# State space stage of a hybrid decoder step: decays from triangular sums, heads in pairs, inputs turned before they are scaled

## What was changed

The inputs are turned to token layout as they come, and multiplied by `dt` when they are read out of PSUM; the products that spread `dt` to channels go. The step products of one pair of heads are written by VectorE as a masked matrix (`steps`: row s, column j holds the step of s where s comes later than j), and TensorE multiplies it with the inclusive triangle, which gives the difference of the running sums itself, in PSUM, where ScalarE takes the exponential directly; the subtraction on VectorE goes. The loop runs over eight pairs with two buffers instead of 16 heads with three. The products of the two heads of a pair in `y_diag` alternate, into the two halves of the output partitions. The products that spread `d_skip` move into the attention stage before, and the B transposes and the score products move ahead of the spreading of the sums. A load of output weights waits for `dA_full` instead of the last `dtE_full`.

```diff
+                if n == NPAGES + 2:
+                    for c in range(SC):
+                        i = mm(ps[:, 6, c:c + 1], sel[:, c, :], dskip[:], start=True, stop=True)
+                    i.then_inc(ac_full, 1)
...
             for t in range(NT + 1):
                 w = P if t < NT else TS
-                i = tr(ps[0:w, 0, t * HS:(t + 1) * HS], dA_T[:, t * P:t * P + w], HS)
+                tr(ps[0:w, 0, t * HS:(t + 1) * HS], dA_T[:, t * P:t * P + w], HS)
+                i = tr(ps[0:w, 0, P + t * HS:P + (t + 1) * HS], dtT[:, t * P:t * P + w], HS)
             i.then_inc(dA_full, 1)
+            pe.wait_ge(silu_done, 1)
+            for t in range(NT + 1):
+                w = P if t < NT else TS
+                for c in range(SC):
+                    i = tr(ps[0:w, 2 * (t + 1) + c // 4, (c % 4) * P:(c % 4 + 1) * P], xc[:, c, t * P:t * P + w], P)
+                i.then_inc(xdt_full, 1)
             pe.wait_ge(dA_ready, 1)
             for t in range(NT):
-                mm(ps[:, 1, t * HS:(t + 1) * HS], incl[:], dA_tok[:, t, :], start=True, stop=True)
-                mm(ps[0:HS, 2, t * P:(t + 1) * P], dA_tok[:, t, :], incl[:], start=True, stop=True)
-            mm(ps[0:TS, 1, NT * HS:(NT + 1) * HS], incl_s[:], dA_tok[0:TS, NT, :], start=True, stop=True)
-            mm(ps[0:HS, 2, SEQ:T], dA_tok[0:TS, NT, :], incl_s[:], start=True, stop=True)
-
-            mm(ps[:, 3, 0:HS], later[:], dA_tok[:, 0, :], start=True, stop=True)
-            mm(ps[:, 3, HS:2 * HS], later[:], dA_tok[:, 0, :], start=True, stop=False)
-            mm(ps[:, 3, HS:2 * HS], ones[:], dA_tok[:, 1, :], start=False, stop=True)
-            mm(ps[:, 3, 2 * HS:3 * HS], later[:], dA_tok[:, 1, :], start=True, stop=True)
-            mm(ps[0:TS, 3, 3 * HS:4 * HS], later_s[:], dA_tok[0:TS, NT, :], start=True, stop=True)
+                mm(ps[0:HS, 1, t * P:(t + 1) * P], dA_tok[:, t, :], incl[:], start=True, stop=True)
+            mm(ps[0:HS, 1, SEQ:T], dA_tok[0:TS, NT, :], incl_s[:], start=True, stop=True)
+
+            mm(ps[:, 0, 0:HS], later[:], dA_tok[:, 0, :], start=True, stop=True)
+            mm(ps[:, 0, HS:2 * HS], later[:], dA_tok[:, 0, :], start=True, stop=False)
+            mm(ps[:, 0, HS:2 * HS], ones[:], dA_tok[:, 1, :], start=False, stop=True)
+            mm(ps[:, 0, 2 * HS:3 * HS], later[:], dA_tok[:, 1, :], start=True, stop=True)
+            mm(ps[0:TS, 0, 3 * HS:4 * HS], later_s[:], dA_tok[0:TS, NT, :], start=True, stop=True).then_inc(ac_full, 1)
+            pe.wait_ge(xdt_out, 1)
+            for t in range(NT + 1):
+                w = P if t < NT else TS
+                for g in range(G):
+                    i = tr(ps[0:w, 2 + t // 2, (t % 2) * G * NS + g * NS:(t % 2) * G * NS + (g + 1) * NS],
+                           xc[:, SC + g, t * P:t * P + w], P)
+            i.then_inc(B_full, 1)
+            pe.wait_ge(xdt_out, 2)
+            for g in range(G):
+                for t in range(NT + 1):
+                    w = P if t < NT else TS
+                    i = mm(ps[0:w, 4 + g, t * P:t * P + w], xc[:, SC + g, t * P:t * P + w],
+                           xc[:, SC + G + g, t * P:t * P + w], start=True, stop=True)
+            i.then_inc(B_full, 1)
+            pe.wait_ge(xdt_out, 3)
+            pe.wait_ge(ac_out, 1)
             for c in range(SC):
-                i = mm(ps[:, 4, c:c + 1], sel[:, c, :], dskip[:], start=True, stop=True)
-            i.then_inc(ac_full, 1)
-
-            pe.wait_ge(ac_out, 1)
-            pe.wait_ge(ac_exp, 1)
-            for c in range(SC):
-                if c >= 2:
-                    pe.wait_ge(xdt_made, c - 1)
-                mm(ps[:, 4 + c % 2, 0:T], sel[:, c, :], dtT[:], start=True, stop=True).then_inc(dtE_full, 1)
                 if c >= 2:
                     pe.wait_ge(eaE_made, c - 1)
                 mm(ps[:, 6 + c % 2, 0:P + TS], sel[:, c, :], acT[:, P:T], start=True, stop=True).then_inc(acE_full, 1)
 
-            pe.wait_ge(xdt_made, SC)
-            for t in range(NT + 1):
-                w = P if t < NT else TS
-                if t == 2:
-                    pe.wait_ge(xdt_out, 1)
-                for c in range(SC):
-                    i = tr(ps[0:w, 2 * (t % 2) + c // 4, (c % 4) * P:(c % 4 + 1) * P], xdtT[:, c, t * P:t * P + w], P)
-                i.then_inc(xdt_full, 1)
-            pe.wait_ge(eaE_made, SC)
-            for t in range(NT + 1):
-                w = P if t < NT else TS
-                for g in range(G):
-                    i = tr(ps[0:w, 4 + t // 2, (t % 2) * G * NS + g * NS:(t % 2) * G * NS + (g + 1) * NS],
-                           xc[:, SC + g, t * P:t * P + w], P)
-            i.then_inc(B_full, 1)
-            for g in range(G):
-                for t in range(NT + 1):
-                    w = P if t < NT else TS
-                    i = mm(ps[0:w, 6 + g, t * P:t * P + w], xc[:, SC + g, t * P:t * P + w],
-                           xc[:, SC + G + g, t * P:t * P + w], start=True, stop=True)
-            i.then_inc(B_full, 1)
-
-
+
+            pe.wait_ge(ac_exp, 1)
...
-            def sums_to_all(h):
-                if h >= 3:
-                    pe.wait_ge(seg_ready, h - 2)
-                mm(ps[:, (0, 1, 4)[h % 3], 0:T], hb[:, h, :], acT[:], start=True, stop=True).then_inc(bc_full, 1)
-
-            def y_diag(h):
-                c, a = divmod(h, 2)
-                pe.wait_ge(sco_ready, h + 1)
+            def decay_sums(c):
+
+
+                pe.wait_ge(steps_ready, c + 1)
+                if c >= 2:
+                    pe.wait_ge(dec_ready, c - 1)
+                for a in range(2):
+                    bank = 4 * (c % 2) + a
+                    for t in range(NT):
+                        mm(ps[:, bank, t * P:(t + 1) * P], steps[c % 2][:, a, t, :], incl[:], start=True, stop=True)
+                    i = mm(ps[0:TS, bank, SEQ:T], steps_s[c % 2][:, a, :], incl_s[:], start=True, stop=True)
+                i.then_inc(seg_full, 1)
+
+            def y_diag(c):
+                pe.wait_ge(sco_ready, c + 1)
                 if c >= 2:
                     pe.wait_ge(yd_out, c - 1)
                 for t in range(NT + 1):
                     w = P if t < NT else TS
-                    i = mm(ps[a * PD:(a + 1) * PD, 2 + c % 2, t * P:t * P + w], xdt_tok[0:w, t, h * PD:(h + 1) * PD],
-                           sco[h % 3][0:w, t * P:t * P + w], start=True, stop=True)
+                    for a in range(2):
+                        h = 2 * c + a
+                        i = mm(ps[a * PD:(a + 1) * PD, 2 + c % 2, t * P:t * P + w], xdt_tok[0:w, t, h * PD:(h + 1) * PD],
+                               sco[c % 2][0:w, a, t * P:t * P + w], start=True, stop=True)
                 i.then_inc(yd_full, 1)
 
-            sums_to_all(0)
-            sums_to_all(1)
-            for h in range(HS):
-                if h + 2 < HS:
-                    sums_to_all(h + 2)
-                y_diag(h)
+            decay_sums(0)
+            decay_sums(1)
+            for c in range(SC):
+                if c + 2 < SC:
+                    decay_sums(c + 2)
+                y_diag(c)
 
 
             for c in range(SC):
...
-            act.wait_ge(ac_full, 1)
+            act.wait_ge(ac_full, 2)
             for t in range(4):
                 w = P if t < 3 else TS
-                i = fn(dend_tok[0:w, t, :], ps[0:w, 3, t * HS:(t + 1) * HS], ACT.Exp)
+                i = fn(dend_tok[0:w, t, :], ps[0:w, 0, t * HS:(t + 1) * HS], ACT.Exp)
             i.then_inc(ac_exp, 1)
+            act.wait_ge(B_full, 1)
+            fn(B_tok[:, 0:2], ps[:, 2, :].rearrange("p (t g n) -> p t g n", t=2, g=G), ACT.Copy)
+            fn(B_tok[0:TS, 2], ps[0:TS, 3, 0:G * NS].rearrange("p (g n) -> p g n", g=G), ACT.Copy).then_inc(bh_out, 1)
             for k in range(SC):
                 act.wait_ge(acE_full, k + 1)
                 fn(eaE[:, k, :], ps[:, 6 + k % 2, 0:P + TS], ACT.Exp).then_inc(eaE_made, 1)
-            act.wait_ge(B_full, 1)
-            fn(B_tok[:, 0:2], ps[:, 4, :].rearrange("p (t g n) -> p t g n", t=2, g=G), ACT.Copy)
-            fn(B_tok[0:TS, 2], ps[0:TS, 5, 0:G * NS].rearrange("p (g n) -> p g n", g=G), ACT.Copy).then_inc(bh_out, 1)
             act.wait_ge(yo_full, 1)
             fn(h1T[:].rearrange("p (g x) -> p g x", g=G), ps[:, 0:2, :], ACT.Copy).then_inc(bh_out, 1)
-            for h in range(HS):
-                act.wait_ge(seg_ready, h + 1)
-                if h >= 3:
-                    act.wait_ge(sco_ready, h - 2)
-                fn(dec[h % 3][:], seg[h % 3][:], ACT.Exp).then_inc(dec_ready, 1)
+            for k in range(SC):
+                act.wait_ge(seg_full, k + 1)
+                if k >= 2:
+                    act.wait_ge(sco_ready, k - 1)
+                fn(dec[k % 2][:], ps[:, 4 * (k % 2):4 * (k % 2) + 2, 0:T], ACT.Exp).then_inc(dec_ready, 1)
...
+                if n == NPAGES + 3:
+                    dve.wait_ge(ac_full, 1)
+                    c.mark(cp(dskE[:], ps[:, 6, 0:SC]))
...
```

(123 more changed lines are left out.)

## The program it belongs to

```python
def ssd_chunked(xs, dt, a, bm, cm, h0, chunk):
    ...
    xdt = (xs.astype(f32) * dt[..., None]).reshape(b, nc, chunk, H, P)
    ...
    acum = jnp.cumsum((dt * a).reshape(b, nc, chunk, H), axis=2)
    causal = jnp.tril(jnp.ones((chunk, chunk), bool))[None, None, :, :, None]
    seg = acum[:, :, :, None, :] - acum[:, :, None, :, :]
    decay = jnp.where(causal, jnp.exp(jnp.where(causal, seg, 0.0)), 0.0)
    scores = jnp.einsum('bclhn,bcshn->bclsh', ch, bh) * decay
    y_diag = jnp.einsum('bclsh,bcshp->bclhp', scores, xdt)
    decay_end = jnp.exp(acum[:, :, -1:, :] - acum)
    states = jnp.einsum('bclhn,bclh,bclhp->bchpn', bh, decay_end, xdt)
    ...
    # y = y_diag + y_off, where y_off carries the state from chunk to chunk
```

## The kernel as it stood

| | us |
|---|---|
| time, median of 3 runs (1913.53 to 1919.34) | 1916.65 |
| time of the profiled execution | 1918.85 |
| span of the profiled execution | 1916.4 |
| TensorE matmul busy | 1735.9 (91%) |
| VectorE busy | 1013.8 (53%) |
| ScalarE busy | 665.9 (35%) |
| loop over the heads starts, on the chain of waits | 758.53 |
| loop over the heads ends (block products of the state follow) | 801.00 |

### Profiler output for the unedited kernel

One profiled execution on the slowest core, in us unless ns is written; L12 is line 12 of the kernel. 1 busy time (PEld: TensorE's weight loads), 2 busy tenths in 40 slices (PEclk: granted clock), 3 DMA queues, 4 the chain that ended last, 5 costly groups with the idle time before them and its releaser, 6 DMA issues.

```text
span 1916.4 us, 32049 instructions
## 1 busy us (share of the span) xinstructions
PE 1735.9 (91%) x13881; PEld 1553.0 (81%) x13881; DVE 1013.8 (53%) x1329; ACT 665.9 (35%) x663; POOL 57.5 (3%) x153
## 2 busy tenths in 40 slices
PE   5888989998678868989995999999999999999997
PEld 3767878887466645647973999999999999999996
DVE  2334454554657423544546556656556466565566
ACT  3333221222733432124235343333333333333344
POOL 3000000000000000010000000000000000000000
PEclk9889999999889975688995999999999999999999
DMA  9677796888368972046881445454545454545441
GB/s 342 242 245 281 245 334 246 313 312 302 114 224 327 392 280 88 12 143 231 279 285 48 158 163 168 161 169 160 170 157 173 157 173 156 174 156 175 155 153 67
DMA packets 183077, 389.50 MB, mean 203 GB/s; under 512 B 7635, under 2 KB 16067, under 8 KB 182641
## 3 DMA queue, kind: packets, MB, share of 16 engines
q1 hardware_dynamic: 179488, 375.68, 56.4%
q0 software_dynamic: 2752, 9.24, 1.4%
q10 hardware_dynamic: 698, 2.55, 0.4%
HBM read 377.03 MB, written 10.41 MB: 202 GB/s over the span
## 4 chain that ended last, share of the span: by engine, by line
PE 79%; DVE 7%; DMA 5%; ACT 4%; issue 2%; SPq 2%; DVEq 0%; ACTq 0%
PE ps L783 14%; PE ps L781 14%; PE ps L782 14%; PE ps L762 6%; PE ps L763 6%; PE ps L764 6%; PE ps L703 4%; PE ps L742 3%; PE ps L963 1%; SPq L449 1%; DMA kring<-in_cache_k_dram 1%; PE ps L1109 1%; DVE wlo L1696 1%; PE ps L1100 1%; PE ps L996 1%
## 5 line engine op out<-in xcount | busy, mean ns | idle before, releaser
L1696 DVE TENSOR_TENSOR wlo<-raw,whi 128x2048 fp32r<-128x2048 f32 x146 | 332.9, 2288 | 206.1 <-ACT whi L1359 204.5
L1359 ACT ACTIVATE whi<-raw 128x2048 fp32r<-128x2048 f32 x145 | 277.6, 1916 | 449.1 <-PE ps L783 372.5
L781 PE MATMUL ps<-h2hi,whi 128*128 128x288 f32 x1408 | 417.2, 296 | 9.5 <-DVE h2lo L1765 8.7
L783 PE MATMUL ps<-h2hi,wlo 128*128 128x288 f32 x1408 | 420.3, 298 | 0.0
L782 PE MATMUL ps<-h2lo,whi 128*128 128x288 f32 x1408 | 416.8, 296 | 0.0
L781 PEld LDWEIGHTS ps<-h2hi,whi 128*128 128x128 f32 x1408 | 265.3, 188 | 10.5 <-DVE h2lo L1765 9.5
L782 PEld LDWEIGHTS ps<-h2lo,whi 128*128 128x128 f32 x1408 | 266.8, 189 | 0.0
L783 PEld LDWEIGHTS ps<-h2hi,wlo 128*128 128x128 f32 x1408 | 265.2, 188 | 0.0
L762 PE MATMUL ps<-hhi,whi_in 128*128 128x288 f32 x704 | 209.8, 298 | 7.7 <-DVE wlo L1696 7.1
L763 PE MATMUL ps<-hlo,whi_in 128*128 128x288 f32 x704 | 209.3, 297 | 0.0
L764 PE MATMUL ps<-hhi,wlo 128*128 128x288 f32 x704 | 209.2, 297 | 0.0
(11 more groups left out here) (429 smaller groups left out, 2399.4 us busy)
## 6 DMA issues: line engine op xcount, KB each, us to landing
raw<-in_w_ffn_in_dram SPq DMA_DIRECT2D x88, 1024.0 KB, 5.0
raw<-in_w_ada_dram SPq DMA_DIRECT2D x84, 1024.0 KB, 8.4
raw<-in_w_in_dram SPq DMA_DIRECT2D x44, 1024.0 KB, 5.4
raw<-in_w_ffn_out_dram SPq DMA_DIRECT2D x44, 1024.0 KB, 5.0
kring<-in_cache_k_dram SPq DMA_DIRECT2D x64, 512.0 KB, 6.0
vring<-in_cache_v_dram SPq DMA_DIRECT2D x64, 512.0 KB, 5.8
raw<-in_w_out_dram SPq DMA_DIRECT2D x14, 1024.0 KB, 7.5
araw<-in_w_ada_dram SPq DMA_DIRECT2D x8, 1024.0 KB, 18.6
```

Source lines behind the costliest of these rows:

```text
L781: mm(o, high[:, q, cols], xh, start=(first and q == 0), stop=False)
L783: i = mm(o, low[:, q, cols], xh, start=False, stop=(last and q == QC - 1))
L1359: fn(high_of(g), landed_at(u), ACT.Copy).then_inc(hi_ready, 1)
L1696: tt(low_of(u), landed_at(u), high_of(g).bitcast(F32), SUB).then_inc(lo_ready, 1)
```

## A guess before measuring

TensorE was taken to bound the stage ahead of and in the head loop, and the feed-forward part behind. The sum was 1916.65 - 19 - 18 = 1880 us, or 1898 with the clock low; range 1867 to 1899.

## On the chip

Faster: a run takes 1.5% less time than it did.

The changed kernel took 1892.30 us (median of four runs: 1876.65, 1890.57, 1894.04, 1895.35) against 1917.34 us before (median of four runs, 1913.53 to 1919.34). The ratio is 0.9849, with a 95% interval of 0.9826 to 0.9872: faster, by about 1.5%. The profiled execution has a span of 1892.2 us, where that of before had 1916.4.

A forecast was written before the change was run, and what follows sets the result against it.

The forecast's parts named there:

- The three terms that were named: Ahead of the head loop: dt spreads (7.7 us) go, d_skip products (3.5) move to attention, a 5.7 wait is mostly filled.
- The 2 us on top: Ahead of the head loop: some overlap of copies was taken to bring the gain to 19 us.
- the gain reaches the end: Behind the stage: its saving reaches the kernel's end, as TensorE also bounds the feed-forward part.
- The step that failed: Head loop: without 16-row products the clock likelier than not rises; the loop takes some 23 us, a gain of 19.
- 5 us were forecast for the loop: Head loop at 1.2 GHz: it gains nothing, or 5 us if the alternating halves overlap.
- The forecast for a loop at the low clock: Whole kernel, if the clock stays low in the head loop: 1898 us.
- The likeliest time, 1880: Whole kernel: 1916.65 less 19 and 18 us gives 1880 us.
- The way to the other side: Head loop: two buffers and a longer ring make TensorE wait, 6 us more a pair, 1926 us; slower by over 0.3%: 0.02.

The follow-up runs named there:

- the change once more: The changed kernel, unaltered, run again beside the others on one chip: 1899.09 us median, against 1920.22 before, ratio 0.9852.

## Afterwards

### Why the prediction was right in its range, and wrong in the loop

The main cause of the measured outcome is the part ahead of the head loop. It fell from 43.8 to 25.0 us because the spread of dt, the d_skip products and a wait of 5.69 us left the chain that sets the end. With this part alone, and the old loop behind it, the stretch from the attention output to the output projection took 127.0 us, against 148.9 before and 125.5 with the whole change, and the kernel had a ratio of 0.9815 (0.9785 to 0.9846). The new loop alone had 0.9916 (0.9882 to 0.9950).

- Ahead of the loop a gain of 19 us was forecast; 18.8 was measured. The three terms that were named held: 16.9 us were counted, and 17.2 left the chain (8.0, 3.5 and 5.7, read from the chain and not run one by one). The 2 us on top, put down to an overlap of copies, came otherwise: 1.4 from the token-layout sums that the new loop does not need, 1.4 because the other sums met a granted clock of 1.00 in place of 0.50, 0.7 from copies, and against that 1.6 for the activation of `xc`, for which the transposes now wait. That the total agrees so closely is partly luck.
- That the gain reaches the end, because the parts behind are bound by TensorE, held for the part ahead. The loop's gain was partly given back: the states of the sequences took 56.4 us after and 53.1 before, and nearly all of the difference lies between the first and the second sequence (8.07 us against 4.83). The granted clock was 0.52 there after the change, and 1.00 before it.
- The step that failed: that the clock would rise in the loop once the products of 16 rows were gone, which was to bring the loop from 42 to 23 us. In both profiles of the change it ran at 0.50 throughout and took 33.5 us. The prediction carried over what full 128x128 products did behind the loop; in the loop half-width products and products of 32 rows stand between them, and there products of 128 rows did not raise the clock. With six products of 512 columns ahead of the new loop it ran at 1.00 throughout and took 20.8 us. So the price at the high clock was right (2.5 us a pair forecast, 2.44 measured), and what was missed is that the level with which this loop begins counts: it was 0.50 in the state products of 3.71 us just ahead, followed by a wait of 1.16 us, which the six products also filled. The old loop, which began at 1.00 in the run with the part ahead alone, fell to 0.50 after 3.0 us, so the level at the start is not the whole rule, and the products of 16 rows may still have had a part in that.
- At the low clock 5 us were forecast for the loop, if the halves overlap; 8.9 came. The 5 was too small by the prediction's own prices: 2.8 + 1.4 us a pair in place of 5.28 makes 8.6. The halves overlap wholly: one head after the other, the same 12 instructions took 2.79 us in place of 1.41, and the loop 44.6 us in place of 33.5. The decay products cost what was estimated (2.8 us a pair; 2.78).
- The forecast for a loop at the low clock was 1898 us, with no gain in the loop, and the measured median is 1892.3. That it came so near is partly luck: 8.9 us were gained in the loop, and 6.0 were lost in the three stretches behind it. The likeliest time, 1880, was missed by 12 us, and the range held because it covers both levels of the clock. The 1880 lies near the two short times, 1876.65 and 1878.19, which had a mean granted clock of 0.949 and 0.952; neither was profiled.
- The way to the other side, that TensorE would wait in every pair for sums, exponential and weighing with two buffers, was not seen: TensorE was busy 9.00 of 9.00 us inside the loop. Its 1926 us do not follow from its own 6 us a pair either, as eight pairs would put 48 us on 1898. VectorE, estimated at 2 us a pair, took 1.7 and did not bind, not even at the high clock (busy 13.41 of 20.8 us, where TensorE was busy for 19.64).

The page TensorE: Matmul & The Clock Gate of the Trainium skill, Part 1, says that the clock has two levels and that the same kernel can run more or fewer of its products at the lower one from run to run. The trace agrees with the first, as the new loop stood at 0.50 in four profiles and at 1.00 in one, and in the one with a wide product in each pair went from one level to the other. The spread of the times, two short ones in eight, fits the second.

What stays open: which executions of the changed kernel find the high clock in the loop, and how much the new loop adds to the part ahead in the median. The intervals of the two ratios, with and without the new loop, overlap. By the stretch it brought 1.5 us behind the new part ahead and 6.5 us behind the old one, in one profile each.

### What to carry to other kernels

A granted clock of 0.50 can last under a fully busy TensorE, here for 33.5 us. Do not carry the level of one stretch over to another with other products; look at the level with which the stretch begins, and price both levels. Products that fill half of the array's columns are worth writing in alternation to the two halves: it halved their time here (1.41 us in place of 2.79) without any other change. Look behind the place of a gain, too: the 17.8 us that the part ahead gained by itself reached the output projection in full, while of the 7.9 us by which the new loop is then shorter no more than 1.5 did.

### What the runs showed of the hardware that was not expected

TensorE was busy for 41.9 of the 42.4 us of the old loop and for all of the 33.5 us of the new one, and the granted clock stayed at 0.50. With six products of 512 columns ahead of it, the same new loop ran wholly at 1.00.

Behind the new loop the clock fell again at the states of the sequences. From the first 16 products there to those of the next sequence it took 8.05 to 8.08 us in six profiles with the new loop, at whatever level the loop had run, and 4.83 and 4.84 us in two with the old loop. What brings the clock down there was not found.

The feed-forward part has the same instructions in all these kernels, and in windows inside it TensorE is busy without a break at a granted clock of 1.00. It still ran at different paces in different executions. Windows of 50 us of the change, of the change once more, and of the part ahead alone:

```profile
1400.00:1450.00 50.00, 50.00 (x377) 50.00 (x377) 30.81 (x36) 17.42 (x14) 1.36 (x6) 1.00 0.49 167
```

```profile
1400.00:1450.00 50.00, 50.00 (x374) 50.00 (x374) 29.13 (x35) 17.00 (x14) 1.36 (x6) 1.00 0.49 167
```

```profile
1400.00:1450.00 50.00, 50.00 (x380) 50.00 (x380) 32.11 (x33) 18.60 (x12) 0.91 (x4) 1.00 0.49 163
```

377, 374 and 380 products in 50 us make 795.9, 802.1 and 790.5 us for the feed-forward part. In the eight profiles the pace had three values: a product followed the last one every 132.2 ns in one profile, every 133.3 in four and every 134.4 in three. The first two windows are the same kernel, so this pace is no effect of the change, and what sets it wasn't found. It moves a time by up to 12 us, half of what the change brought, and is the reason why the stretches of the stage, and not the totals, carry the comparisons here.
